# A hybrid decoder step on eight cores: special rows in quarters, sample vectors in pairs, a reordered start, and folded weights in other PSUM banks

### What does this kernel compute?

```python
h = rmsnorm(x, g_mix)
u, q, f, v, og, ga, gb = split(h @ w_in)                  # 1024 -> 512 x5, 1024 x2
ya = ((trailing_mean(u, windows 2/4/8/16) - u) per group @ w_pool * pool_scale) @ w_a
fg = lb + (1 - lb) * sigmoid(f);  k = 1 - fg
S_t = diag(fg_t) S_{t-1} + k_t outer v_t;  o_t = S_t^T silu(q_t)      # 4 heads of 128 x 128
yb = (rmsnorm(o, g_onorm) * silu(og)) @ w_b
x = x + (sigmoid(ga) * ya + sigmoid(gb) * yb) @ w_out
x = x + relu(rmsnorm(x, g_mlp) @ w_up)**2 @ w_down        # 1024 -> 4096 -> 1024
y = rmsnorm(x, g_final)
```

### Which lines change?

- The v and og units of the 32 special rows: each k step becomes four multiplies of 128 columns on four 32-column lanes of the array (results on partitions 32j); the evictions copy the four pieces.
- The sample rows of the MLP up projection: no more a 16-column multiply beside each 512-column one in group 3, but one unit with the sample rows stationary and the weights moving, on four lanes; its squares are turned back by eight transposes.
- The samples' broadcasts of v go two at a time, from two groups of 32 rows, into banks 4 and 6.
- At the start the rows are squared, scaled and transposed in the order x0, x1, special, x2, x3; DVE squares x1; the f block is loaded in two halves, issued once x0 has landed.
- Units of group 0 ahead of the recurrence take six banks in turn instead of four. `fold_wa` uses banks 4 and 5 in place of the common ones, its two halves are evicted by DVE and ACT, and its scaling goes from POOL to ACT. `pool_end(0, 3)` moves behind `smb(1)`.

```diff
@@ TensorE
                 for k in range(8):
-                    i = h.matmul(ps[0:rows, b, :], lhsT=H[:, k, c:c + rows], rhs=W[:, k, :], start=(k == 0), stop=(k == 7))
+                    if t < 0:
+                        for j in range(4):
+                            i = h.matmul(ps[lane(j), b, 0:128], lhsT=H[:, k, 0:32], rhs=W[:, k, 128 * j:128 * j + 128], start=(k == 0), stop=(k == 7))
+                    else:
+                        i = h.matmul(ps[:, b, :], lhsT=H[:, k, c:c + 128], rhs=W[:, k, :], start=(k == 0), stop=(k == 7))
...
             def fold_wa(gg):
+                if gg == 0:
+                    h.wait_ge(S["wa_in"], 16)
+                    h.wait_ge(S["fold1"], 4)
                 for half in range(2):
-                    b, free = banks.one(("fold", gg, half), S["fold"], 2 * gg + half + 1)
...
+                    if gg == 0 and banks.freed[4 + half]:
+                        h.wait_ge(*banks.freed[4 + half])
+                    if gg > 0:
+                        h.wait_ge(S["foldA" if half else "fold"], gg)
+                    h.matmul(ps[:, 4 + half, :], lhsT=wpb[:, gg * 128:(gg + 1) * 128], rhs=wa[:, gg, half * 512:(half + 1) * 512], start=True, stop=True).then_inc(S["fold_mm"], 1)
...
             def sample_pv(b):
...
-                h.matmul(ps[:, bk, :], lhsT=ident_b[0:32, b:b + 1].to_broadcast([32, 128]), rhs=v_sp[0:32, :], start=True, stop=True).then_inc(S["spv_mm"], 1)
+                for j in range(2):
+                    r = 32 * j + b + j
+                    h.matmul(ps[:, 4 + 2 * j, :], lhsT=ident_b[lane(j), r:r + 1].to_broadcast([32, 128]), rhs=v_sp[lane(j), :], start=True, stop=True).then_inc(S["spv_mm"], 1)
...
                 og_unit(g, 0)
                 og_unit(g, 1)
+                if g == 0:
+                    fold_wa(0)
                 r_a(g, 0)
                 og_unit(g, 2)
                 if g == 0:
-                    fold_wa(0)
+                    fold_wa(1)
                 og_unit(g, 3)
                 if g == 0:
+                    fold_wa(2)
                     og_unit(0, -1)
-                    fold_wa(1)
+                    fold_wa(3)
                 r_o(g, 0)
...
-            for t in range(-1, 4):
+            for t in (0, 1, -1, 2, 3):
                 xt(0, t)
...
             meta_state()
+            banks.n = 4
             recurrence_and_a(0)
...
                 for k in range(8):
-                    w = W[:, k, c:c + 128]
-                    if g == 3:
-                        h.matmul(ps[:, 3, 16 * f:16 * f + 16], lhsT=w, rhs=h23[:, k, 512:528], start=(k == 0), stop=(k == 7))
...
+            def up_samples():
+                h.wait_ge(S["d_x"], 11)
+                for a in range(2):
+                    for k in range(8):
+                        for j in range(4):
+                            i = h.matmul(ps[lane(j), 4 + a, :], lhsT=h23[:, k, 496:528], rhs=wblk[4 * a + j][:, k, :], start=(k == 0), stop=(k == 7))
+                i.then_inc(S["ups_mm"], 1)
...
@@ VectorE
             def recurrence_and_a(g):
                 k = 4 * g
+                if g == 0:
+                    fold_ev(0)
                 A_ev(k)
                 if g == 0:
-                    fold_ev(0, 0)
-                    fold_ev(0, 1)
-                    fold_ev(1, 0)
-                    fold_ev(1, 1)
+                    fold_ev(1)
+                    fold_ev(2)
+                    fold_ev(3)
                 T_(k)
                 smb(k + 1)
                 if g == 0:
-                    fold_ev(2, 0)
-                    fold_ev(2, 1)
+                    pool_end(0, 3)
...
             smb(0)
-            pool_end(0, 3)
             recurrence_and_a(0)
@@ GpSimd: the loads
             h.wait_ge(Sx[0], 16)
-            x_rs(0, -1)
-            h.wait_ge(Sx[1], 16)
-            load_block("f")
+            load_f(0)
+            load_f(1)
             x_rs(0, 0)
             load_block("v")
```

More of the change, by code:

```diff
@@ L62, in __init__ @@
         self.at = 0
-        self.freed = [None] * 4
+        self.n = 6
+        self.freed = [None] * 6
         self.home = {}
     def one(self, unit, sem, value):
-        b = self.at % 4
+        b = self.at % self.n
         self.at += 1
@@ L149, in build_program @@
         wblk = [view(o_w + 8192 * i, 4096, BF16).rearrange("p (k n) -> p k n", k=8) for i in range(9)]
+        wf = [view(o_w + 4096 * i, 2048, BF16).rearrange("p (k n) -> p k n", k=8) for i in range(2)]
         wa = view(take(8192), 4096, BF16).rearrange("p (c n) -> p c n", c=4)
@@ L194, in build_program @@
         osT = keep(64, F32).rearrange("p (h t) -> p h t", h=4)
-        v_sp = keep(512, BF16)
-        sog_sp = keep(512, BF16)
+        o_vs = take(2048)
+        v_sp = view(o_vs, 512, BF16)
+        sog_sp = view(o_vs + 1024, 512, BF16)
+        u2s = view(o_vs, 1024, BF16).rearrange("p (a n) -> p a n", a=2)
         o_ue = take(8704)
@@ L270, in pO, with lane, sqi @@
             return ps[:, 4 + k % 2, :].rearrange("p (h n) -> p h n", h=4)
+        def lane(j):
+            return slice(32 * j, 32 * j + 32)
         banks = Banks()
         def xi(g, t):
-            return 4 * g + t + 2
+            return 4 * g + t + 2 if g else {0: 1, 1: 2, -1: 3, 2: 4, 3: 5}[t]
+        def sqi(g, t):
+            return 4 * g + t + 1 if g else {0: 1, -1: 2, 2: 3, 3: 4}[t]
         def ti(g, t):
@@ L297, in dn, with un @@
             return 4 * g + t if g < 3 else (12, 14, 15, 16, 13)[t]
+        def un(g, f):
+            return 32 * g + f + 1 + (2 if g == 3 and f > 0 else 0)
         def kti(k):
@@ L394, in f_unit @@
                         h.wait_ge(S["hTs"], g)
-                feature(("f", g, m), wblk[SLOT["f"]], m, g, S["f_mm"], S["sf_"], ci(g, m))
+                if g == 0 and m == 2:
+                    h.wait_ge(S["f2_in"], 16)
+                feature(("f", g, m), wf[m // 2], m % 2, g, S["f_mm"], S["sf_"], ci(g, m))
             def u_unit(g, m):
@@ L419, in tokens @@
                 H = hT[g % 2]
-                rows, c = (32, 0) if t < 0 else (128, base(g) + 128 * t)
+                c = 0 if t < 0 else base(g) + 128 * t
                 b, free = banks.one(unit, sem, value)
@@ L444, in ya_unit @@
                     if g == 0:
-                        h.wait_ge(S["fold"], 8)
+                        h.wait_ge(S["fold"], 4)
+                        h.wait_ge(S["foldA"], 4)
                 for c in range(4):
@@ L557, in r_o @@
                 h.wait_ge(S["AT"], k + 1)
+                if k == 0:
+                    h.wait_ge(S["fold"], 4)
                 if k >= 2:
@@ L602, in fold_wa @@
             def fold_wa(gg):
+                if gg == 0:
+                    h.wait_ge(S["wa_in"], 16)
+                    h.wait_ge(S["fold1"], 4)
                 for half in range(2):
-                    b, free = banks.one(("fold", gg, half), S["fold"], 2 * gg + half + 1)
[L605 to L610, removed]
+                    if gg == 0 and banks.freed[4 + half]:
[3 more added lines that the diff above has]
+                    h.matmul(ps[:, 4 + half, :], lhsT=wpb[:, gg * 128:(gg + 1) * 128], rhs=wa[:, gg, half * 512:(half + 1) * 512], start=True, stop=True).then_inc(S["fold_mm"], 1)
             def sample_pv(b):
                 g = 1 + b // 8
-                bk = 4 if b % 2 == 0 else 6
                 if b % 8 == 0:
                     h.wait_ge(S["ob"], obi(4 * g + 2))
-                elif b % 8 == 1:
                     h.wait_ge(S["Tst"], 4 * g + 5)
+                    h.wait_ge(S["v_sp2"], 1)
                 else:
-                    h.wait_ge(S["skv"], b - 1)
-                h.matmul(ps[:, bk, :], lhsT=ident_b[0:32, b:b + 1].to_broadcast([32, 128]), rhs=v_sp[0:32, :], start=True, stop=True).then_inc(S["spv_mm"], 1)
+                    h.wait_ge(S["skv"], b)
+                for j in range(2):
+                    r = 32 * j + b + j
+                    h.matmul(ps[:, 4 + 2 * j, :], lhsT=ident_b[lane(j), r:r + 1].to_broadcast([32, 128]), rhs=v_sp[lane(j), :], start=True, stop=True).then_inc(S["spv_mm"], 1)
             def sample_o(b):
@@ L790, in up_unit @@
                 c = (f % 4) * 128
-                n = 32 * g + f + 1
-                if g == 3:
[L794 to L799, removed]
+                b, free = banks.one(("up", g, f), S["rt"], un(g, f))
                 for x in free:
@@ L806, in up_unit, with up_samples_turned @@
                 for k in range(8):
-                    w = W[:, k, c:c + 128]
-                    if g == 3:
-                        h.matmul(ps[:, 3, 16 * f:16 * f + 16], lhsT=w, rhs=h23[:, k, 512:528], start=(k == 0), stop=(k == 7))
-                        i = h.matmul(ps[:, b, :], lhsT=w, rhs=h23[:, k, 0:512], start=(k == 0), stop=(k == 7))
-                    else:
-                        i = h.matmul(ps[:, b, :], lhsT=w, rhs=h2[:, k, :], start=(k == 0), stop=(k == 7))
-                i.then_inc(S["up_mm"], 1)
```

(137 more changed lines are left out.)

54 lines of the change are left out of this document (19 added, 35 removed).

### What did one profiled run look like?

How to read it: one execution, slowest core, us unless ns; L and a number is a source line. 1 busy time by engine, 2 the same in 40 slices (tenths; PEclk the granted TensorE clock), 3 DMA queues, 4 the chain that set the end, 5 groups by cost and what they waited for, 6 DMA issues and landing times.

```text
span 908.4 us, 14697 instructions; the slowest of 8 cores (903.1 to 908.4 us)
## 1 busy us (share of the span) xinstructions
PE 870.2 (96%) x4912; PEld 422.7 (47%) x4912; DVE 424.9 (47%) x706; ACT 324.2 (36%) x561; POOL 215.8 (24%) x288
## 2 busy tenths in 40 slices
PE   1898999999999999999999999999999999999996
PEld 1565654454444444454444444444444444455443
DVE  4476646675767767573563213442133422233232
ACT  4454526364455536442143312333023321233311
POOL 4082330644335451734300100001000010000200
PEclk9999999999999999999999999999999999999999
DMA  7999973546282643996799812104133001300011
GB/s 151 176 161 211 153 147 120 146 119 173 66 232 63 143 139 140 181 196 119 141 218 213 139 70 73 44 1 64 55 90 75 1 24 47 116 1 2 10 40 47
DMA packets 84677, 97.75 MB, mean 108 GB/s; under 512 B 39661, under 2 KB 56685, under 8 KB 84588
## 3 DMA queue, kind: packets, MB, share of 16 engines
q1 hardware_dynamic: 69132, 66.10, 26.8%
q0 software_dynamic: 15264, 30.41, 22.3%
q10 hardware_dynamic: 208, 0.30, 0.2%
HBM read 92.34 MB, written 26.11 MB: 130 GB/s over the span
## 4 chain that ended last, share of the span: by engine, by line
PE 89%; DMA 3%; DVE 3%; issue 2%; ACT 1%; POOL 1%; DVEq 0%; ACTq 0%; SPq 0%; POOLq 0%
PE ps L845 24%; PE ps L812 18%; PE ps L385 14%; PE ps L810 7%; PE ps L503 6%; PE ps L425 5%; PE ps L382 3%; PE ps L447 3%; PE ps L383 2%; PE ps L462 2%; DMA arena<-w_in 1%; DMA arena<-meta 1%; DMA arena<-sth 1%; DVE arena L1266 1%; PE ps L535 0%
## 5 line engine op out<-in xcount | busy, mean ns | idle before, releaser
L845 PE MATMUL ps<-arena 128*128 128x512 bf16 x1024 | 221.8, 379 | 0.0
L812 PE MATMUL ps<-arena 128*128 128x512 bf16 x768 | 166.3, 379 | 0.0
L845 PEld LDWEIGHTS ps<-arena 128*128 128x128 bf16 x1024 | 100.1, 98 | 120.9 <-issue 0.4
L385 PE MATMUL ps<-arena 128*128 128x512 bf16 x672 | 154.3, 379 | 1.0 <-DVE arena L1399 0.7
L1652 DVE TENSOR_TENSOR arena<-arena 128x512 bf16<-128x512 f32 x128 | 88.3, 692 | 124.7 <-ACT arena L1192 124.7
L1192 ACT ACTIVATE arena<-ps 128x512 f32<-128x512 f32 x128 | 76.4, 597 | 149.4 <-PE ps L812 105.3
L1761 POOL TENSOR_SCALAR arena<-arena 128x1 f32<-128x1 f32 (+3 forms) x67 | 15.5, 231 | 454.0 <-ACT arena L1204 407.1
L812 PEld LDWEIGHTS ps<-arena 128*128 128x128 bf16 x768 | 75.1, 98 | 90.8 <-issue 0.4
L1204 ACT ACTIVATE arena<-arena 128x1024 bf16<-128x1024 f32 (+2 forms) x35 | 36.1, 1033 | 192.0 <-DVE arena L1669 171.5
L385 PEld LDWEIGHTS ps<-arena 128*128 128x128 bf16 x672 | 64.5, 98 | 77.9 <-issue 2.8
L1669 DVE SCALAR_TENSOR_TENSOR arena<-ps,arena 128x1024 f32<-128x1024 f32 x15 | 19.3, 1283 | 112.9 <-PE ps L845 112.9
(11 more groups left out here) (154 smaller groups left out, 929.3 us busy)
## 6 DMA issues: line engine op xcount, KB each, us to landing
arena<-xp SPq DMA_DIRECT2D x32, 512.0 KB, 5.7
arena<-w_in POOLq DMA_DIRECT2D x9, 1024.0 KB, 27.7
x1d<-arena SPq DMA_DIRECT2D x16, 512.0 KB, 4.2
arena<-w_up POOLq DMA_DIRECT2D x8, 1024.0 KB, 16.2
arena<-x1d SPq DMA_DIRECT2D x16, 512.0 KB, 4.2
y_p<-arena SPq DMA_DIRECT2D x15, 512.0 KB, 2.9
h2d<-arena SPq DMA_DIRECT2D x16, 256.0 KB, 2.7
arena<-sth SPq DMA_DIRECT2D x16, 256.0 KB, 4.3
```

What stands on the lines that cost most here:

```text
L385: i = h.matmul(ps[:, b, :], lhsT=w, rhs=H[:, k, 0:512], start=(k == 0), stop=(k == 7))
L812: i = h.matmul(ps[:, b, :], lhsT=w, rhs=h2[:, k, :], start=(k == 0), stop=(k == 7))
L845: i = h.matmul(ps[0:rows, b + half, :], lhsT=aT[:, f, 128 * t:128 * t + rows], rhs=wdn[f][:, half * 512:(half + 1) * 512], start=(f == 0), ...
```

### What were the times without the change?

| | before |
|---|---|
| median of 3 runs | 910.53 us (908.78 to 910.55) |
| profiled execution, its time | 909.94 us |
| its span, slowest core | 908.4 us (cores 903.1 to 908.4) |
| TensorE (PE) busy | 870.2 us, 96% of the span |
| VectorE (DVE) busy | 424.9 us, 47% |
| ScalarE (ACT) busy | 324.2 us, 36% |
| GpSimd (POOL) busy | 215.8 us, 24% |
| PE's share of the chain that ended last | 89% |

### What was expected?

The prediction took TensorE to bound the kernel, busy for 96% of the span. Its five terms summed to 12.3 us gained, or 898.2 us; it said 899 us for what might stay behind VectorE's chain, range 894 to 906 us.

### What happened to the run time?

About level: a run takes 0.36% less time than it did.

The changed kernel takes 907.38 us (median; 906.83 to 908.03), against 910.86 us before: a ratio of 0.9964, 95% interval 0.9954 to 0.9974. That is about 3.3 us faster, and 8 us slower than forecast.

What follows compares the result with a forecast made beforehand.

Steps and rivals of the forecast that it cites:

- The term of the paired broadcasts: Samples' recurrence: the sixteen broadcasts of v, costing 3.5 us, should halve when issued as pairs, 1.7 us gained.
- The start: Kernel start: TensorE's 2.95 us wait for the f block should go, counted as 2.5 to 3 us, said 3.
- the limit that was named: Kernel start: once the f wait is gone, the rows' chain on VectorE was to be the limit; 2.5 to 3 us gained.
- The special rows: The special rows' two units, costing 3.8 us, should halve at least, 2 us gained.
- The folds: Where w_a is folded: bank waits and slow og multiplies, about 5.2 us, of which 3.5 us was counted as gained.
- the half-speed multiplies in the forecast's sum: og units where w_a is folded: sixteen multiplies take 5.33 us where 3.5 us would do.
- The up projection: Group 3's up units: a four-lane sample unit with eight transposes, some 4.1 us, replaces 6.2 us; 2.1 us gained.
- The rival in the forecast: Before the recurrence: f transfer delays rows, added copies lengthen the chain, idle time and lower clock return; about 913 us; slower 0.06.

### Why was the prediction wrong?

The forecast was 899 us, 12.3 us gained in five terms; measured were 907.38 us, about 3.3 us gained. The term of the paired broadcasts came out with the wrong sign: 1.7 us forecast as a gain, about 5.6 us lost, 7.3 us of the miss of 9.0 us. The other four came out in direction and together somewhat small: 10.6 us forecast, and 8.9 us gained by the kernel that has them without the pairs (a ratio of 0.9902 to 909.18 us).

- **The step that failed: "the sixteen broadcasts ... should halve as pairs, 1.7 us".** It counted multiplies and not the order. The pairs do run at the same time. But a broadcast, which copies a sample's v to all 128 partitions for VectorE's update of that sample's state, fills a PSUM bank that this update must empty; single broadcasts alternated between two banks, and a pair needs both. So TensorE asks for VectorE's state update one sample earlier than it did, and for ScalarE's cast soon after. In the groups with samples TensorE waited for these two 6.4 us in place of 0.5 us, on the slowest core. This is the main cause of the measured outcome: with single broadcasts put back and all else as changed, the kernel took 899.65 and 900.91 us, and the pairs put alone into the kernel before cost 5.3 us (914.51 against 909.18 us). With the pairs kept and their places moved, the kernel took 899.33 to 900.32 us: it was the order, not the multiplies. The multiplies themselves were priced too low: 0.217 us is the spacing of full 128-row multiplies, while a single broadcast held TensorE for 0.31 us before (206.82 to 207.13 us) and a pair holds it for 0.32 us (202.65 to 202.97 us), some 2.4 us for the eight pairs.
- **The start, 3 us forecast.** The first projection starts 3.15 us earlier by the median of the cores; with the traces of the three other kernels, of which two have the new start, it is 2.3 to 3.2 us. Right; the limit that was named, VectorE's chain over the rows, is what it now waits for, 1.7 us on every core. On three of the eight cores it had waited for that chain before too, and not for the f block.
- **The special rows, 2 us forecast.** Both units together fell from 3.8 to 1.3 us of busy time, more than forecast. The v unit's share did not show: the stretch from the first projection to the recurrence's first scores took 40.67 us before and 40.65 us after, though the unit is more than a microsecond shorter. On the slowest core TensorE now waits 2.8 us in this stretch where it waited 1.8 us: 1.15 us for ScalarE to empty a bank (0.60 us before), 0.86 us for VectorE's last step before the scores (0.57), 0.65 us for VectorE to empty a v unit's bank (0.62), and 0.15 us for which the trace names no cause. That a chain through ScalarE and VectorE takes back this saving is read from the traces; no run put it to a test of its own.
- **The folds, 3.5 us forecast.** From the first scores to group 0's output projection the median core gained 3.4 us, and that includes the special rows' og unit, more than a microsecond by its busy time; so the folds brought some 2.2 us there, by estimate, and on the slowest core of each trace, where the stretch fell from 75.96 to 70.97 us, some 3.8 us. The wait of 2.15 us went, as forecast. But the half-speed multiplies in the forecast's sum were those of the slowest core: of the eight cores before only two show a lower clock there. A gate unit behind the folds now waits 1.76 us for ScalarE.
- **The up projection, 2.1 us forecast.** 61.63 us became 59.37 us: 2.3 us, and 3.6 us for the 64 lane multiplies, as the like-shaped unit of the down projection had shown. Right.

The rival in the forecast, that the f transfer and the added copies would bring idle time and the lower clock back at the start, did not come true: the recurrence's first scores come 3.2 us earlier on the median core, and no core's granted clock falls there. The slower rival that was missed lies where the saved multiplies stood: between two engines that hand a bank back and forth.

The loss on the median core was 5.0 us; the core that sets the time lost 7.0 us in the same two groups (206.99 against 200.00 us on the slowest core of each trace), because its granted clock fell from 2.4 to 1.2 GHz after the last pair's wait in both groups. The slowest core had also gained more in group 0, 7.6 us against the median's 6.6 us, since the core that was slowest before had one of the two clock falls at the folds.

### What carries over to other kernels?

Before two small operations are merged, list what each of them waits for: the merged one waits for the last of all, and in an engine that works in order everything behind it waits too. Count the saving in that engine's time (some 2.4 us here) against the slack that each operation had (here the broadcasts never waited, so the slack was invisible as idle time and had to be read from the distance between the update's end and the broadcast's start: the update that the last pair of a group needs ended 2.0 us after the place where the pair was put). A merged operation wants a new place in the order, and so do those that use its result.

### What did the runs show of the hardware?

The two multiplies of a pair, on two groups of 32 rows, start 3 to 6 ns apart in the trace, and the four quarters of a step on four lanes within 10 ns, with mostly 56 ns from one step of 128 columns to the next. The Trainium skill, "TensorE: Matmul & The Clock Gate", section "Why this matters for your kernels", says that multiplies with few rows in distinct row groups run concurrently and start within 4 ns; six of the eight pairs on the slowest core agree, two start 6 ns apart.

A wait can bring the clock down on one core and not on another. The stretches around the last pair's wait in groups 1 and 2 (length, PE busy, clock), on the slowest core, where the waits were 1.66 and 2.20 us:

```profile
221.00:228.00 7.00, 5.34 (x24) 0.76 0.14 45
321.00:330.00 9.00, 6.80 (x31) 0.84 0.40 117
```

and on another core of the same execution, where they were 1.59 and 1.62 us:

```profile
221.00:228.00 7.00, 6.41 (x37) 1.00 0.25 76
321.00:330.00 9.00, 7.38 (x42) 1.00 0.23 70
```

The granted clock fell from 2.4 to 1.2 GHz for a while on the first, so its mean was 0.76 and 0.84, and stayed at 1.00 on the second. (The busy times of 221 to 228 us do not compare: on the second core most of the wait lies ahead of that stretch.) In group 1 the two waits are nearly the same length, 1.66 and 1.59 us. Of the six cores with whole records, four without such a fall took 204.6 to 204.7 us in the two groups, one with a fall in one group 206.0 us, and the one with a fall in both 207.0 us. In the kernel before and in those with single or with moved pairs no core shows one there. The Trainium skill's page "TensorE: Matmul & The Clock Gate", section "What's actually happening", calls the lower clock the default state, which activity releases; the falls behind idle time here agree with that, and that a fall follows a wait on some cores and not on others is what these traces add.
